# The MLP of a streaming encoder layer computed by Strassen's block scheme, with quadrant sums on GpSimd

## Chip, cores and metric

The kernel runs on one core of a Trainium2 chip. The metric is the device time of one launch in microseconds (us). All arrays are float32. Every large matrix product is made of three fp32r passes: an operand is split into a rounded part (hi) and the rest (lo), and hi·hi, hi·lo and lo·hi are summed.

## The reference, cut to what matters

One layer over 576 tokens (512 of a prompt, 64 of a sample), model width 2048, MLP width 8192:

```
h = LN0(x)
z = h @ w_in;  o = concat(window attention, forgetting attention)
h = LN1(alpha*h + o @ w_o)
h = LN2(alpha*h + relu(h @ w_up)^2 @ w_down)
y = h + sigmoid(h @ w_pg + b_pg) * (p @ w_pe)
```

## The kernel before, in words

Activations lie with features on the 128 partitions and the 576 tokens in the free dimension: 16 feature tiles of 128x576 (KT = 16). `x_hi` and `x_lo` hold the split input of the current product, `acc` the residual sum. Weights come from DRAM as a stream of units of 128x1024 through a ring of four slots: SyncE fetches (`w_raw`), ScalarE rounds (`w_hi`, L700), VectorE subtracts (`w_lo`, L1020). `Ahead` says how far these splits run ahead of the work around them. TensorE does six matmuls of 128 rows by 288 columns for a 128x128 block of weights (`products`, L354): three passes, each for the two halves of the tokens. A tile of the up projection (16 blocks) is 96 matmuls, a tile of a down step (4 blocks) 24.

The MLP has 16 blocks of 512 hidden features (FF_BLOCKS). For a block `up` makes 4 hidden tiles, ScalarE takes relu, VectorE squares and splits them (`hidden`), and `down` adds 16 output tiles onto `acc` from PSUM (`residual`, L1316). The order is up(0), then up(k+1) and down(k) for 15 blocks, then the last down. up(0) is a `quad`: its four tiles run side by side while LN1 is still handing out feature tiles (`ln_apply`: VectorE subtracts the mean and multiplies by the root, L1085 and L1087, ScalarE applies gain and bias and rounds, VectorE makes `x_lo`, L1093). In the last down VectorE also centres and sums for LN2 (L1030, L1036, L1039) as each tile of `acc` comes. After it `p @ w_pe` (16 tiles, `pe_out`) fills TensorE while LN2's moments are worked out, then LN2's `ln_apply` and the gate product (`T_PG`) with `y` as its output.

GpSimd makes its own part of the attention stage (products with the cosine, L1465, duplicates of keys and queries, L1448) and issues its DMAs; in the MLP it does nothing. All engines follow an order written out by hand, with semaphores.

## Time and profile before

| | |
|---|---|
| median of 3 runs | 2939.48 us (2939.46 to 2941.07) |
| the profiled execution | 2940.1 us, its span 2938.5 us |
| TensorE matmul busy | 2829.5 us (96%) |
| VectorE / ScalarE / GpSimd busy | 1244.3 / 857.7 / 120.7 us |
| granted TensorE clock, mean | 0.985 of 2.4 GHz |
| moved by DMA | 230.77 MB, mean 79 GB/s |

The busy share is that of the whole span; a granted clock of 1.00 is the level of 2.4 GHz, 0.50 that of 1.2 GHz. GpSimd is called POOL in the rows, VectorE DVE, ScalarE ACT, TensorE PE (PEld for its weight loads), SyncE SP.

### The profile page before, as it was taken

What the parts mean: (1) busy time and instruction counts of PE and PEld (TensorE: products, weight loads), DVE (VectorE), ACT (ScalarE), POOL (GpSimd) and SP (SyncE); (2) the same over time, 40 slices, a digit from 0 to 9 for tenths busy, and PEclk for the clock granted to TensorE, in tenths of its full rate; (3) what the DMA queues carried; (4) which work ended last, traced back from release to release, by engine and by line L of the source; (5) the groups of instructions that cost most, each with busy time, mean ns of one, the idle gap of its engine ahead of it and who ended that gap; (6) DMA issues with size and microseconds to landing.
All of it is one profiled execution on the core that took longest, in us unless ns stands there. A gap on an engine that the chain in (4) does not pass through costs nothing.

```text
span 2938.5 us, 51013 instructions
## 1 busy us (share of the span) xinstructions
PE 2829.5 (96%) x21021; PEld 2756.2 (94%) x21021; DVE 1244.3 (42%) x1759; ACT 857.7 (29%) x1377; POOL 120.7 (4%) x190
## 2 busy tenths in 40 slices
PE   7799999999899889999999999999999999998998
PEld 6688899999899889999999999999999999997998
DVE  7544444434644373334333333333333333355732
ACT  4344343433522162212221221221122212213511
POOL 0200121111100000000000000000000000000000
PEclk9899999999999989999999999999999999999999
DMA  4111122222222222222222222222222222221231
GB/s 167 47 36 31 57 85 79 74 72 81 63 60 77 72 69 91 80 87 82 84 80 86 87 83 87 87 76 87 87 79 87 80 87 85 81 75 62 89 111 53
DMA packets 65273, 230.77 MB, mean 79 GB/s; under 512 B 9280, under 2 KB 10176, under 8 KB 64576
## 3 DMA queue, kind: packets, MB, share of 16 engines
q1 hardware_dynamic: 57312, 211.31, 22.6%
q0 software_dynamic: 6160, 15.41, 1.6%
q8 instruction: 164, 2.69, 0.4%
q10 hardware_dynamic: 1616, 1.18, 0.1%
q14 instruction: 21, 0.17, 0.0%
HBM read 217.71 MB, written 10.16 MB: 78 GB/s over the span
## 4 chain that ended last, share of the span: by engine, by line
PE 92%; DVE 3%; issue 2%; ACT 2%; DMA 1%; ACTq 0%; DVEq 0%; POOL 0%; POOLq 0%
PE tile L354 81%; PE misc L519 3%; PE misc L354 3%; PE misc L499 1%; PE misc L463 1%; PE misc L462 1%; ACT w_hi L700 1%; DMA sv<-in_swa_cv 1%; DVE stat L1102 0%; PE misc L502 0%; PE misc L441 0%; PE misc L467 0%; PE tile L553 0%; DVE st L1036 0%; DVE acc L1030 0%
## 5 line engine op out<-in xcount | busy, mean ns | idle before, releaser
L354 PE MATMUL tile<-x_hi,w_hi 128*128 128x288 f32 (+1 forms) x4000 | 881.0, 302 | 27.4 <-DVE x_lo L1093 12.7
L354 PE MATMUL tile<-x_hi,w_lo 128*128 128x288 f32 (+1 forms) x4000 | 856.6, 296 | 0.0
L354 PE MATMUL tile<-x_lo,w_hi 128*128 128x288 f32 (+1 forms) x4000 | 855.9, 296 | 0.0
L354 PEld LDWEIGHTS tile<-x_hi,w_hi 128*128 128x128 f32 (+1 forms) x4000 | 639.9, 189 | 54.6 <-issue 43.8
L354 PEld LDWEIGHTS tile<-x_lo,w_hi 128*128 128x128 f32 (+1 forms) x4000 | 643.4, 189 | 1.1
L354 PEld LDWEIGHTS tile<-x_hi,w_lo 128*128 128x128 f32 (+1 forms) x4000 | 643.3, 189 | 1.2
L700 ACT ACTIVATE w_hi<-w_raw 128x1024 fp32r<-128x1024 f32 x394 | 406.4, 1053 | 621.9 <-PE tile L354 605.1
L1020 DVE TENSOR_TENSOR w_lo<-w_raw,w_hi 128x1024 fp32r<-128x1024 f32 x394 | 474.4, 1222 | 204.5 <-ACT w_hi L700 204.5
L354 PE MATMUL tile<-hid_hi,w_hi 128*128 128x288 f32 x2048 | 437.2, 295 | 8.0 <-DVE acc L1316 8.0
L354 PE MATMUL tile<-hid_lo,w_hi 128*128 128x288 f32 x2048 | 437.3, 294 | 0.0
L354 PE MATMUL tile<-hid_hi,w_lo 128*128 128x288 f32 x2048 | 434.4, 293 | 0.0
L1316 DVE TENSOR_TENSOR acc<-acc,tile 128x576 f32<-128x576 f32 x256 | 193.0, 754 | 410.8 <-PE tile L354 410.7
L354 PEld LDWEIGHTS tile<-hid_hi,w_hi 128*128 128x128 f32 x2048 | 326.1, 187 | 9.1 <-DVE w_lo L1020 9.0
L354 PEld LDWEIGHTS tile<-hid_hi,w_lo 128*128 128x128 f32 x2048 | 327.6, 188 | 0.0
L354 PEld LDWEIGHTS tile<-hid_lo,w_hi 128*128 128x128 f32 x2048 | 327.0, 188 | 0.0
L1348 DVE TENSOR_TENSOR st<-st 128x576 f32<-128x576 f32 x64 | 48.5, 759 | 511.2 <-ACT st L948 510.9
L948 ACT ACTIVATE st<-tile 128x576 f32<-128x576 f32 x62 | 40.5, 653 | 562.2 <-PE tile L354 562.2
L1102 DVE TENSOR_REDUCE stat<-misc 128x1 f32<-128x257 f32 (+7 forms) x160 | 73.9, 462 | 187.5 <-PE misc L467 107.2
L749 ACT ACTIVATE f_p<-misc,stat 128x128 f32<-128x128 f32 (+2 forms) x80 | 45.7, 571 | 166.4 <-DVE stat L1102 166.4
L1569 POOL DMA_DIRECT2D out_y<-st x16 | 8.7, 543 | 1854.7 <-DVE st L1413 1841.7
L1350 DVE TENSOR_TENSOR hid_lo<-st,hid_hi 128x576 fp32r<-128x576 f32 x64 | 48.5, 759 | 48.2 <-ACT hid_hi L700 48.2
L749 ACT ACTIVATE s_p<-misc,stat 128x129 f32<-128x129 f32 (+2 forms) x80 | 35.6, 444 | 110.2 <-DVE stat L1102 110.2
(216 smaller groups left out, 1951.7 us busy)
## 6 DMA issues: line engine op xcount, KB each, us to landing
w_raw<-in_w SPq DMA_DIRECT2D x394, 512.0 KB, 3.5
acc<-in_x SPq DMA_DIRECT2D x4, 1152.0 KB, 9.4
out_y<-st POOLq DMA_DIRECT2D x16, 288.0 KB, 2.6
out_fox_v<-v_t POOLq DMA_DIRECT2D x8, 288.0 KB, 2.4
out_fox_k<-k_t POOLq DMA_DIRECT2D x8, 288.0 KB, 2.4
c_t<-in_ck POOLq DMA_DIRECT2D x8, 256.0 KB, 3.0
c_v<-in_cv POOLq DMA_DIRECT2D x8, 256.0 KB, 3.0
p_raw<-in_p POOLq DMA_DIRECT2D x1, 576.0 KB, 4.1
```

The costliest lines, as they stand in the source:

```text
L354: ins = nc.tensor.matmul(dst[:, h, :], w, x[:, h * HALF:(h + 1) * HALF], start=first and a == 0, stop=last and a == 2)
L462: nc.tensor.matmul(dst, q1[:, head, lhs], ka[:, head, key:key + width], start=True, stop=False)
L463: last = nc.tensor.matmul(dst, qb[:, head, lhs], kb[:, head, key:key + width], start=False, stop=mask is None)
L519: ins = nc.tensor.matmul(dst, vt[0:keys, at, 64 * head:64 * head + 64], pt[0:keys, s % 2, width * k:width * k + width], start=k == 0, stop ...
L700: return nc.scalar.activation(out, in_, func, scale=scale)
L749: nc.scalar.activation(p[:, j % 4, 0:width], scores_ps[:, at:at + width], ACT.Exp, bias=stat[:, s, 0:1], scale=1.0, accum_out=stat[:, s, 1 ...
L948: nc.scalar.activation(halves(WK), tile_ps(n), ACT.Relu).then_inc(tile_free[n % 2], 1)
L1020: V.tensor_tensor(w_lo[:, u % RING, :], w_raw[:, u % RING, :], w_hi[:, u % RING, :], ALU.subtract)\
L1102: V.reduce_max(stat[:, j % 3, 0:1], scores_ps[:, at:at + width], AX, negate=True).then_inc(negmax, 1)
L1316: V.tensor_tensor(halves(d), halves(d), tile_ps(n), ALU.add).then_inc(tile_free[n % 2], 1)
L1348: V.tensor_tensor(WK2, WK, WK, ALU.mult).then_inc(hsq_done, 1)
L1350: V.tensor_tensor(hid_lo[:, m // 4 % 2, m % 4, :], WK2, hid_hi[:, m // 4 % 2, m % 4, :], ALU.subtract)\
```

## The change

Block 0 of the up projection stays as it is. All other MLP products are made by Winograd's form of Strassen's scheme: a product of a 2x2 block matrix of weights with a 2x2 block matrix of activations takes 7 products of blocks in place of 8.

- **Batches.** An up batch makes 2 hidden tiles (128 features each, 30 batches); its weights are four quadrants of 128x1024, its activations the 2x2 blocks (upper or lower 8 feature tiles) x (first or second 288 tokens). A down batch (32) takes 4 pairs of hidden tiles (a chunk, 8 in all) onto a quarter of the outputs. Each batch is 7 products in the order P1, P2, P6, P5, P7, P3, P4 of 24 matmuls of 288 columns. Products that add up to a result share a PSUM bank, and a bank is read out between them (`take`, `take_down`), so P6, P7, P3 and P4 wait for the readout of the product two before.
- **Weights.** SyncE loads quadrants into two sets of four buffers (`quadrant`; for a down batch sixteen DMAs of 512-byte pieces). GpSimd makes four sums of 128x1024 in place for each batch (`weight_sum`). Each of the 7 operands is rounded by ScalarE (`operand_hi`) and split by VectorE (`operand_lo`) into three pairs of buffers, two products ahead.
- **Activations.** For the up batches four sums for each pair of feature tiles are made by GpSimd (`temps`) while LN1 is applied, and split. Each pair of hidden tiles is squared, four sums are made of it by VectorE (`hidden_temps`), seven blocks are rounded and split (`operands_hi`, `operands_lo`, 128x2016) and written to DRAM (`hidden_out`). The down batches load them back by chunks (`chunk_in`). The residual h is written to DRAM after LN1 (`h_out`) and loaded back for the down batches.
- **LN2.** The centring and summing in the last down goes. After the last product TensorE transposes `acc` (`ln_group`, 20 groups) in between the tiles of `p @ w_pe`, and VectorE takes statistics from PSUM as in LN0.
- The LNs work in place in `acc`; the gate stage adds onto `acc` and stores from it.

Each engine walks through the products in slots: in slot g TensorE does product g, ScalarE and VectorE read out product g-1 and prepare operand g+2, GpSimd makes the sum for g+3. The core of the diff:

```diff
+FF_PAIRS = 2 * FF_BLOCKS
+UPS = FF_PAIRS - FIRST_PAIR
+CHUNKS = 8
+DOWNS = 4 * CHUNKS
...
+P1, P2, P6, P5, P7, P3, P4 = range(7)
+PRODUCTS = 7 * BATCHES
+SOURCE = {P1: 0, P2: 1, P6: 0, P5: 2, P7: 2, P3: 1, P4: 3}
+SUMS_NEEDED = {P1: 0, P2: 0, P6: 2, P5: 1, P7: 3, P3: 4, P4: 0}
+SAVED = {P1: 0, P2: 1, P3: 2, P6: 3, P5: 4, P7: 5, P4: 6}
...
+        def up_banks(n):
+            return tiles_ps[1][:, n % 2, 0:HALF], tiles_ps[0][:, 0, 0:HALF], tiles_ps[0][:, 1, 0:HALF]
+        def down_banks(n):
+            return misc_halves(1024 * (n % 2)), tiles_ps[0][:, :, 0:HALF], tiles_ps[1][:, :, 0:HALF]
+        def bank_of(n, s):
+            return (up_banks(n) if n < UPS else down_banks(n))[1 if s == P2 else 2 if s in (P5, P3) else 0]
...
+            def quadrant(n, q):
+                dst = raw[n % 2][q]
+                if n < UPS:
+                    v = n + FIRST_PAIR
+                    u = U_MLP - 8 + 16 * (v // 2) + 4 * (v % 2) + q
+                    sp.dma_start(dst[:, :], t["w"][u:u + 1].rearrange("o p c -> p (o c)")).then_inc(raw_landed[n % 2][q], 16)
+                    return
...
+                for b in range(2):
+                    k = 2 * c + b
+                    u = U_MLP + 16 + 16 * k if k < FF_BLOCKS - 1 else U_MLP + 8 + 16 * k
+                    dst_ = dst.rearrange("p (r b t c) -> p r b t c", r=2, b=2, t=2)
+                    for r in range(2):
+                        src_ = t["w"][u + 2 * bb + r].rearrange("p (t q h c) -> p t q h c", t=2, q=2, h=2)
+                        sp.dma_start(dst_[:, r, b], src_[:, :, par, row, :]).then_inc(raw_landed[n % 2][q], 16)
...
+            for n in range(2, BATCHES):
+                sp.wait_ge(op_ready, 7 * (n - 2) + 6)
+                for q in range(3):
+                    quadrant(n, q)
+                sp.wait_ge(op_ready, 7 * (n - 2) + 7)
+                quadrant(n, 3)
...
-            def down_unit(n, u, hs, i=None, dn=0, du=0, between=None):
-                pe.wait_ge(w_split, lin(RING + u + 1, i, du))
...
+            def block_product(dst, hi, lo, bh, bl, first, last):
+                for a, (w, b) in enumerate(((hi, bh), (hi, bl), (lo, bh))):
+                    ins = nc.tensor.matmul(dst, w, b, start=first and a == 0, stop=last and a == 2, skip_group_check=True)
+                return ins
...
+                if s in (P6, P7, P3, P4):
+                    pe.wait_ge(evac[{P6: P1, P7: P6, P3: P5, P4: P7}[s]], n + 1)
...
+            def product(g):
+                n, s = batch_of(g)
+                dst, slot = bank_of(n, s), g % 3
+                fresh = s in (P1, P2, P5)
+                pe.wait_ge(op_ready, g + 1)
+                if n < UPS:
+                    up_free(n, s)
+                    for k in range(8):
+                        if n == 0 and s == P6:
+                            pe.wait_ge(temp_ready, k + 1)
+                        cut = slice(128 * k, 128 * k + 128)
+                        ins = block_product(dst, o_hi[slot][:, cut], o_lo[slot][:, cut], *up_operand(s, k),
+                                            fresh and k == 0, k == 7)
+                else:
+                    c, bb = (n - UPS) // 4, (n - UPS) % 4
+                    down_free(n, s)
+                    if bb == 0:
+                        pe.wait_ge(dop_landed[s][c % 2], 16 * (c // 2 + 1))
+                    for r in range(2):
+                        for k in range(4):
+                            cut = slice(512 * r + 128 * k, 512 * r + 128 * k + 128)
+                            at = 4 * (c % 2) + k
+                            ins = block_product(dst[:, r, :], o_hi[slot][:, cut], o_lo[slot][:, cut],
+                                                dop[:, REGION[s], 0, at, :], dop[:, REGION[s], 1, at, :],
+                                                fresh and k == 0, k == 3)
+                ins.then_inc(prod_done, 1)
...
+            def ln_group(i):
+                q, tt = i // 5, i % 5
+                n = token_count(tt)
+                if i >= 4:
+                    pe.wait_ge(st_taken, 20 + i - 3)
+                for k in range(4):
+                    ins = nc.tensor.transpose(misc[0:n, 512 * (i % 4) + 128 * k:512 * (i % 4) + 128 * k + 128],
+                                              acc[:, 4 * q + k, 128 * tt:128 * tt + n], ident[:, :])
...
+            def operand_hi(g):
+                n, s = batch_of(g)
+                act.wait_ge(raw_landed[n % 2][SOURCE[s]], raw_count(n))
+                if SUMS_NEEDED[s]:
+                    act.wait_ge(sum_done, 4 * n + SUMS_NEEDED[s])
+                operand_free(act, g)
+                copy(o_hi[g % 3][:, :], raw[n % 2][SOURCE[s]][:, :]).then_inc(op_hi_done, 1)
...
+            def squares(v, blk):
+                nc.scalar.activation(f_blk[:, 0:4, :], blk[:, :, :], ACT.Square).then_inc(square_done, 1)
...
+            def mlp_slot(g):
+                if 0 < g <= LAST_UP:
+                    take(*batch_of(g - 1))
+                if g + 2 < PRODUCTS:
+                    operand_hi(g + 2)
+                if g < 0 or g >= LAST_UP + 7:
+                    return
+                n, s = batch_of(g)
+                if s == 0:
+                    if n:
+                        hidden(n - 1)
+                    else:
+                        hidden_first(0, c_blk)
+                        squares(0, c_blk)
+                        hidden_first(1, c_two)
+                if s == 2:
+                    operands_hi(n + FIRST_PAIR - 1 if n else 0)
...
+            def operand_lo(g):
+                n, s = batch_of(g)
+                dve.wait_ge(op_hi_done, g + 1)
+                V.tensor_tensor(o_lo[g % 3][:, :], raw[n % 2][SOURCE[s]][:, :], o_hi[g % 3][:, :], ALU.subtract)\
+                    .then_inc(op_ready, 1)
...
+                V.tensor_tensor(c_blk[:, k, :], c_blk[:, k, :], bank_of(n, s), ALU.add).then_inc(evac[s], 1)
...
+                if c == 0 and s in (P1, P6, P5, P4):
+                    V.scalar_tensor_tensor(dst, dst, ALPHA, bank_of(n, s), ALU.mult, ALU.add).then_inc(down_evac, 1)
+                else:
+                    V.tensor_tensor(dst, dst, bank_of(n, s), ALU.add).then_inc(down_evac, 1)
...
+            def hidden_temps(v):
+                b12, b11, b21, b22, t2, t1, t3, t4 = (f_blk[:, k, :] for k in range(8))
+                dve.wait_ge(square_done, v + 1)
+                if v:
+                    dve.wait_ge(f_ready, v)
+                V.tensor_tensor(t1, b12, b11, ALU.subtract).then_inc(f_made, 1)
+                V.tensor_tensor(t3, b22, b12, ALU.subtract).then_inc(f_made, 1)
+                dve.wait_ge(f_made, 4 * v + 1)
+                V.tensor_tensor(t2, b22, t1, ALU.subtract).then_inc(f_made, 1)
+                dve.wait_ge(f_made, 4 * v + 3)
+                V.tensor_tensor(t4, b21, t2, ALU.subtract).then_inc(f_made, 1)
+            def operands_lo(v):
+                dve.wait_ge(f_hi_done, v + 1)
+                V.tensor_tensor(staging(x_lo), f_blk[:, 1:8, :], staging(x_hi), ALU.subtract).then_inc(f_ready, 1)
...
+            def mlp_slot(g):
+                if g > 0:
+                    n, s = batch_of(g - 1)
+                    if n < UPS:
+                        take(n, s)
+                    else:
+                        take_down(n, s)
+                if g + 2 < PRODUCTS:
+                    operand_lo(g + 2)
+                if g < 0 or g >= LAST_UP + 7:
+                    return
+                n, s = batch_of(g)
+                v = n + FIRST_PAIR - 1 if n else 0
+                if s == 1:
+                    hidden_temps(v)
+                if s == 4:
+                    operands_lo(v)
...
+            def temps(k):
+                b11, b12 = acc[:, k, 0:HALF], acc[:, k, HALF:TOK]
+                b21, b22 = acc[:, 8 + k, 0:HALF], acc[:, 8 + k, HALF:TOK]
+                t2, t1, t3, t4 = (t_f[:, k, j, 1, :] for j in range(4))
+                pool.wait_ge(ln_h, KT + 8 + k + 1)
+                if k >= 6:
+                    pool.wait_ge(h_saved[k - 6], 16)
+                    pool.wait_ge(x_ready, 2 + 2 * KT + 8)
+                    pool.wait_ge(temp_made, 4 * k)
+                P.tensor_tensor(t1, b12, b11, ALU.subtract).then_inc(temp_made, 1)
+                P.tensor_tensor(t3, b22, b12, ALU.subtract).then_inc(temp_made, 1)
+                pool.wait_ge(temp_made, 4 * k + 2)
+                P.tensor_tensor(t2, b22, t1, ALU.subtract).then_inc(temp_made, 1)
+                pool.wait_ge(temp_made, 4 * k + 3)
+                P.tensor_tensor(t4, b21, t2, ALU.subtract).then_inc(temp_made, 1)
...
+            def hidden_out(v):
+                pool.wait_ge(f_ready, v + 1)
+                if v:
+                    pool.wait_ge(hid_saved, 32 * v)
+                for hl, x in enumerate((x_hi, x_lo)):
+                    pool.dma_start(hid_saved_at[:, :, hl, v, :].rearrange("j p c -> p j c"), staging(x).bitcast(f32))\
+                        .then_inc(hid_saved, 16)
+            def chunk_in(c, s):
+                pool.dma_start(dop[:, REGION[s], :, 4 * (c % 2):4 * (c % 2) + 4, :].bitcast(f32),
+                               hid_saved_at[SAVED[s], :, :, 4 * c:4 * c + 4, :]).then_inc(dop_landed[s][c % 2], 16)
...
+            def weight_sum(g):
+                n, s = batch_of(g)
+                r11, r12, r21, r22 = raw[n % 2]
+                landed = raw_landed[n % 2]
+                if s == P2:
+                    pool.wait_ge(landed[2], raw_count(n))
+                    pool.wait_ge(landed[3], raw_count(n))
+                    P.tensor_tensor(r21[:, :], r21[:, :], r22[:, :], ALU.add).then_inc(sum_done, 1)
+                if s == P6:
+                    pool.wait_ge(op_ready, 7 * n + P1 + 1)
+                    pool.wait_ge(sum_done, 4 * n + 1)
+                    P.tensor_tensor(r11[:, :], r21[:, :], r11[:, :], ALU.subtract).then_inc(sum_done, 1)
+                if s == P7:
+                    pool.wait_ge(op_ready, 7 * n + P5 + 1)
+                    pool.wait_ge(sum_done, 4 * n + 2)
+                    P.tensor_tensor(r21[:, :], r22[:, :], r11[:, :], ALU.subtract).then_inc(sum_done, 1)
+                if s == P3:
+                    pool.wait_ge(op_ready, 7 * n + P2 + 1)
+                    pool.wait_ge(landed[1], raw_count(n))
+                    pool.wait_ge(sum_done, 4 * n + 2)
+                    P.tensor_tensor(r12[:, :], r12[:, :], r11[:, :], ALU.subtract).then_inc(sum_done, 1)
...
+            def pool_slot(g):
+                if g + 3 < PRODUCTS:
+                    weight_sum(g + 3)
+                n, s = batch_of(g)
+                if g < 0:
+                    return
+                if n <= UPS and s == 5:
+                    hidden_out(n + FIRST_PAIR - 1 if n else 0)
+                if n == 1 and s == 1:
+                    hidden_out(1)
+                if g == LAST_UP - 1:
+                    pool.wait_ge(prod_done, g)
+                    chunk_in(0, P1)
+                    chunk_in(0, P2)
+                if g == LAST_UP:
+                    pool.wait_ge(prod_done, g)
+                    acc_in(0, 0, 4)
+                    for k in (P6, P5, P7):
+                        chunk_in(0, k)
+                if g == LAST_UP + 5:
+                    chunk_one()
+                if g == LAST_UP + 6:
+                    for k in range(7):
+                        chunk_in(1, k)
+                c, bb = (n - UPS) // 4, (n - UPS) % 4
...
```

## Rows read from the trace of the kernel before

**Rows 1.** The page's parts 1, 2 and 4.

```profile
PE 2829.5 (96%) x21021; PEld 2756.2 (94%) x21021; DVE 1244.3 (42%) x1759; ACT 857.7 (29%) x1377; POOL 120.7 (4%) x190
PEclk9899999999999989999999999999999999999999
...
PE 92%; DVE 3%; issue 2%; ACT 2%; DMA 1%; ACTq 0%; DVEq 0%; POOL 0%; POOLq 0%
```

**Rows 2.** By stretch: PE, PEld (then DVE, ACT, POOL) busy, clock, DMA share, GB/s.

```profile
1093.60:2613.90 1520.30, 1520.30 (x11517) 1520.30 (x11516) 1.00 0.26 84
...
2630.00:2680.00 50.00, 39.51 (x288) 38.05 (x287) 39.42 (x55) 13.94 (x18) 0.00 (x0) 1.00 0.21 64
```

**Rows 3.** Groups by form: busy, mean ns of one, idle before.

```profile
L1020 DVE TENSOR_TENSOR w_lo<-w_raw,w_hi 128x1024 fp32r<-128x1024 f32 x394 | 474.4, 1222 | 204.5 <-ACT w_hi L700 204.5
L1316 DVE TENSOR_TENSOR acc<-acc,tile 128x576 f32<-128x576 f32 x256 | 193.0, 754 | 410.8 <-PE tile L354 410.7
L700 ACT ACTIVATE w_hi<-w_raw 128x1024 fp32r<-128x1024 f32 x394 | 406.4, 1053 | 621.9 <-PE tile L354 605.1 <-DMA rows_c<-acc 10.8 <-PE misc L354 5.2
L700 ACT ACTIVATE p_hi<-p_raw 128x1152 fp32r<-128x1152 f32 x1 | 1.2, 1153 | 0.0
L700 ACT ACTIVATE f_pt<-misc 128x320 f32<-128x320 f32 x16 | 7.0, 438 | 33.9 <-PE misc L502 33.9
```

**Rows 4.** The same view, GpSimd: its arithmetic and DMA requests.

```profile
L1465 POOL TENSOR_TENSOR k_rot<-z_t,cos_t 128x576 f32<-128x576 f32 x1 | 1.4, 1431 | 10.8 <-ACT z_t L700 10.8
L1448 POOL CAST fq<-fq 64x576 fp32r<-64x576 f32 x16 | 10.7, 666 | 92.4 <-ACT fq L700 91.2 <-POOL fq L1448 1.0
L1448 POOL CAST sk<-sk 64x128 fp32r<-64x128 f32 x2 | 0.9, 446 | 72.4 <-ACT sk L700 72.3
L1540 POOL DMA_DIRECT2D fc<-rows_c x16 | 8.1, 505 | 1.0 <-issue 0.2
L1530 POOL DMA_DIRECT2D out_fox_v<-v_t x8 | 4.4, 547 | 136.6 <-ACT v_t L700 117.9 <-issue 18.8
```

**Rows 5.** Timeline of VectorE and GpSimd side by side: start, us, engine.

```profile
367.75 0.75 DVE L1137 SCALAR_TENSOR_TENSOR fk<-k_t,fk 64x576 fp32r<-64x576 f32 x1 [5.36 <-ACT fk L700]
367.83 1.20 POOL L1448 CAST fk<-fk 64x576 fp32r<-64x576 f32 x1
368.54 1.11 DVE L1137 SCALAR_TENSOR_TENSOR fk<-k_t,fk 64x576 fp32r<-64x576 f32 x1
...
141.41 1.62 POOL L1465 TENSOR_TENSOR rot<-z_t,cos_t 128x576 f32<-128x576 f32 x1 [3.56 <-ACT z_t L700]
141.88 1.27 DVE L1110 TENSOR_SCALAR s_p<-s_p,stat 128x193 f32<-128x193 f32 x1
```

**Rows 6.** TensorE's timeline where the quad ends and the next tile begins.

```profile
1088.72 0.42 PE L354 MATMUL misc<-x_hi,w_lo 128*128 128x288 f32 x2
1091.91 0.85 PE L354 MATMUL tile<-x_hi,w_hi 128*128 128x288 f32 x2 [2.77 <-ACT st L948]
1092.56 0.68 PE L354 MATMUL tile<-x_lo,w_hi 128*128 128x288 f32 x2
1094.92 0.42 PE L354 MATMUL tile<-x_hi,w_hi 128*128 128x288 f32 x2
```

**Rows 7.** VectorE's timeline near the end of LN1's application.

```profile
1052.46 0.76 DVE L1087 TENSOR_TENSOR acc<-acc,st 128x576 f32<-128x576 f32 x1
...
1074.81 0.76 DVE L1093 TENSOR_TENSOR x_lo<-st,x_hi 128x576 fp32r<-128x576 f32 x1 [1.30 <-ACT x_hi L700]
```

**Rows 8.** TensorE's timeline after the last down, and before the gate.

```profile
2676.77 0.29 PE L354 MATMUL tile<-p_hi,w_hi 128*128 128x288 f32 x1
...
2722.34 3.22 PE tile L354 x12
```

**Rows 9.** LN0: its transposes on TensorE, VectorE's statistics.

```profile
15.65 1.91 PE L415 MATMUL misc<-ident_f,acc 128*128 128x128 f32 x16
...
L1047 DVE BATCH_NORM_STATS2 bst<-tile 128x6 f32<-128x512 f32 x10 | 6.6, 685 | 7.8 <-PE tile L415 7.7
```

More of the change, by code:

```diff
@@ L784, in _ @@
             ln_mean(0)
-            ln_apply(0, 0, acc, False, U_KV)
+            ln_apply(0, 0, U_KV)
             def window(dst, src, n):
@@ L1570, in _, with h_out @@
-            with pool.Fori(0, 8) as i:
-                for j in range(2):
-                    store(T_PG + j, i)
+            def h_out(q):
+                pool.wait_ge(ln_h, KT + 4 * q + 4)
+                pool.dma_start(h_at[:, 4 * q:4 * q + 4, :], acc[:, 4 * q:4 * q + 4, :]).then_inc(h_saved[q], 16)
+            def temps(k):
[13 more added lines that the diff above has]
+                P.tensor_tensor(t4, b21, t2, ALU.subtract).then_inc(temp_made, 1)
```

574 lines of the change are left out of this document (350 added, 224 removed).

## The prediction

> **What bounds the kernel now.** I read the page's parts 1, 2 and 4 first: TensorE is busy 96% of the span, the chain that ended last is TensorE for 92% of it, and the granted clock stands at 2.4 GHz nearly throughout [rows 1]. Then the busy time by stretch. From 1093.6 to 2613.9 us, 15 of the 16 up and down blocks, TensorE has no idle time: 11,517 matmuls in 1520.3 us, 0.1320 us for one of 288 columns. DMA has 0.26 of its engines busy there at 84 GB/s. In the last down VectorE is busy 39.4 of 50 us and TensorE 39.5: there VectorE sets the pace [rows 2]. So a matmul less in the MLP is worth 0.132 us, as long as the others keep up with 24 matmuls, 3.17 us, for a product, and 7 × 3.17 = 22.2 us for a batch.
>
> **Matmuls.** Before, 16 blocks of 768: 12,288. After, 384 (block 0's up) + 30 × 168 + 32 × 168 = 10,800. Saved: 1,488 × 0.132 = **196.4 us**. The price of one is taken as unchanged: same 288 columns, same three passes; that 24 in a row now go into one PSUM bank, where the halves alternated, has no row. I give it 0, since the weight loads already lie under the matmuls [rows 1].
>
> **The last down.** Its matmuls begin at 2613.9 and end at 2676.8 [rows 2, 8]: 62.9 us for 384, which at 0.132 take 50.7. LN2's centring and sums leave it: **-12.2 us**.
>
> **Prices for the rest.** ScalarE: 1.05 us for 1024 columns, 1.15 for 1152, 0.44 for 320 from PSUM [rows 3]; so 0.4 for a readout of 288, and 1.9 for 2016. VectorE: 0.75 for 576 and 1.22 for 1024 columns [rows 3], 1.05 ns a column: 0.45 for 288, 2.25 for 2016; queued ones overlap by 0.1. GpSimd's subtraction of 1024 columns has no row. The nearest is 128x576 in 1.43 us: by proportion 2.54. Its casts of 128 and 576 columns take 0.45 and 0.67 [rows 4], a fixed part of 0.38, which gives 0.38 + 1024 × 1.82 ns = 2.25. I take 2.4. The Trainium skill (GPSIMD Engine Reference, Instruction dispatch) puts a two-input loop at about 2.5 cycles an element, 2.1 us at 1.2 GHz before fixed costs: my value with 0.3 for them.
>
> **VectorE against GpSimd.** By sums alone all fit in 22.2 us. GpSimd: 4 × 2.4 = 9.6. VectorE in an up batch: 7 × 1.15 + 1.7 (`hidden_temps`) + 2.25 + 3 × 0.45 = 13.4; in a down batch 7 × 1.15 + 7 × 0.75 = 13.3. ScalarE in an up batch: 7 × 1.05 + 4 × 0.4 + 2 × 1.15 + 1.9 = 13.2. But the two don't run side by side. VectorE's instruction with two SBUF inputs and GpSimd's cast that began 0.08 us behind it took turns: the cast lasted 1.20 us, not 0.67, VectorE's next 1.11, not 0.75; and a VectorE instruction that began inside GpSimd's product of 1.62 us lasted until that had ended [rows 4, 5]. The operand splits, `hidden_temps` and `operands_lo` all have two SBUF inputs; the readouts have one. The Trainium skill (SBUF — State Buffer, Who interferes with whom) says the same of every such pair: the loser blocks for the whole instruction. With that rule an up batch comes out as in the next paragraph, without it at 22.2.
>
> **The up batch, from the end of P1 (T = 0).** ScalarE comes out of relu and square at 0.7, reads P1 out (1.1), rounds P5's operand (2.1); VectorE splits it (3.3). Now GpSimd's sum for P7 starts, and VectorE's four `hidden_temps` are next in its queue. They alternate: behind one or two temps the sum for P7 holds the port to about 6.0, then a temp, then the sum for P3 to 8.7, then a temp. If t4, which waits for t2, gets in before the next batch's first sum, the temps are done at 9.2; if not, at 11.6. ScalarE, in order, has rounded P7's operand (7.1), waits for the temps, does `operands_hi` (1.9) and only then reads P6 out: 11.5 or 13.9. VectorE splits P7's operand by 12.4 or 13.2. TensorE would start P7 at 3 × 3.17 = 9.5; it starts at 12.5 or 14.1. Behind it nothing more is lost: P3's and P4's operands and the readouts of P5 and P7 are there when wanted, to 0.1 us. With VectorE's queue served first (temps done at 4.9, sums at 7.3 and 9.8) P7 starts at 11.0 and P3 is late by 0.9 more. So an up batch costs 22.2 + 3.0 or 4.6; bounds 0 and 6.3 (below). I take the middle, 3.8: 30 × 3.8 = **+114 us**. It is the largest term behind the first and the least certain.
>
> **The down batch.** No `hidden_temps`, no `operands_hi`. P7's sum 2.4 to 4.8, its rounding to 5.9, P3's sum holds the port to 7.3, P7's split to 8.4, readout of P6 9.2: before 9.5. The next batch's first sum holds the port to 10.8, P3's split 11.9, readout of P5 12.6: before 12.7. It fits with nothing to spare; 0 to 0.3 late, 32 × 0.15 = **+5 us** (0 to 30). Transfers: 2 MB of weights and 2.06 MB of operands in 22.2 us are 183 GB/s, by proportion 0.57 of the engines [rows 2]; weights are asked for more than 15 us ahead. I hold them hidden, the 512-byte pieces too; if each cost three times its share, they would not be.
>
> **LN1 and the first batch.** At 1052.5 VectorE has normalised half the tiles, at 1074.8 it has made the last `x_lo` [rows 7]: 22 us of two-input work, to which five temp splits of 1.36 come. GpSimd's 32 subtractions of 288 columns (0.7 to 0.9 each, some 0.6 on the port) fall into the same stretch: 22 + 7 + 19 = 48, so 1101. Behind the temps GpSimd makes the first batch's two sums (4.8); ScalarE, in order, rounds that operand (1.05) before it reads the quad's tiles out (0.8), which frees P1's bank: 1107.7, where the next tile began at 1091.9. The wait of 2.8 us before cost a stretch at 0.68 us a pair instead of 0.42 [rows 6], some 1.7 us; a longer one costs as much again. With the first batch's second pair of hidden tiles: **+20 us** (8 to 35).
>
> **From up to down.** Chunk 0's first operands are asked for one product ahead: 1.18 MB each is 3.7 us at the rate of [rows 2], longer than a product. P3's and P4's must wait until the last hidden tiles have been split (five products on), written and landed. Estimate **+12 us** once (5 to 20).
>
> **Tail.** Before, 45.6 us from the first `p @ w_pe` matmul to the gate's first [rows 8]. After: 2.1 for the last readout and split, 10 tiles of 1.6 with 8 transposes of 0.12 [rows 9] = 25.5, two more 3.2, broadcast 3.4, four tiles 6.4, then mean, gain and split 6.5: 47.1. The statistics, 20 × 0.69 = 13.7, lie under these. **+1.5 us** (-3 to +6). `h_out`, the p load, stores from `acc` and the in-place LNs: 0, under TensorE's work; the gate's last steps are the same.
>
> **Sum.** -196.4 - 12.2 + 5 + 20 + 12 + 1.5 = -170.1 without the port's price; +114 gives -56.1. Against the profiled execution's 2940.1 (span 2938.5; the median of the runs is 0.6 less): **2884 us**. The point of no gain is 170.1 / 30 = 5.7 us more per up batch.
>
> **The rivals.**
> - *The port costs nothing here.* Casts and a scaling showed the blocking, no subtraction on both sides did [rows 5]; or the order of grants favours VectorE and the 9.5 us are held. 2940 - 170 = 2770.
> - *The clock falls in every up batch* (the other side). A wait of 2.8 us was followed by a stretch at 1.2 GHz [rows 6]; waits of up to 4.6 us before each P7 could do it 30 times. At 4.6 + 1.7 a batch: 30 × 6.3 = 189, so 2959. For it: the size of the wait; against it: a wait of 3.0 is just the size of the known one. It decides from 5.7 us a batch.
> - *GpSimd's DMA requests.* 128 rows cost it 0.55 us, 4 rows 0.51 [rows 4]: by that slope the 896 pieces of each `hidden_out` request cost 0.8. If the cost went with the pieces, 7 × 0.55 = 3.8, twice per up batch, the sum for P6 would come some 5 us late: 2884 + 150, about 3030.
> - *The down batches slip too*: P3's chain late by 2 us in each: 2884 + 64 = 2948.
>
> **Chances.** My forecast 0.56 (its own range 2850 to 2925), no port cost 0.15, clock 0.15, requests 0.07, down batches 0.07. The range for 8 in 10 is 2770 to 2965. A difference under 0.2% (6 us) can't be told from none here. Faster: 0.55 + 0.15 + 0.04 of the rest = 0.74; same 0.05; slower 0.21.
>
> **What would show it.** TensorE's matmuls in the MLP about 1,490 fewer at 0.132; in up batches one wait before P7, released by ScalarE's readout, of 3 to 4.6 us and a period of 25 to 27; down batches at 22.2 to 22.5 with TensorE busy throughout; GpSimd's sums longer than 2.4 us and VectorE's splits longer than 1.22 where they meet; a gap of some 10 us between quad and P1, and one before chunk 0's P3. It is wrong if sums and splits overlap at their own lengths, if the granted clock shows 0.5 in every batch, or if a matmul into one bank costs more than 0.132.

## The result: 1.8% slower, and the profile after

The changed kernel takes **2992.35 us** (median of 4 runs, 2990.32 to 2995.29), the kernel before 2939.47 (4 runs, 2936.20 to 2941.07): a ratio of 1.018, 95% interval 1.016 to 1.020. The prediction had 2884 us with a range of 2770 to 2965, so the time lies outside it, on the other side of no change. The profiled execution took 2995.3 us by itself, its span 2993.7; the sums below are made against that.

The page's parts 1, 2 and 4 of the changed kernel, for [rows 1]:

```profile
PE 2723.3 (91%) x19589; PEld 2641.3 (88%) x19589; DVE 1834.5 (61%) x1998; ACT 1132.7 (38%) x1633; POOL 899.6 (30%) x597
PE   7799999999899877888888888859999999999898
PEclk8899999999999888999999999989999999999999
...
PE 67%; DVE 12%; issue 9%; ACT 6%; POOL 3%; DMA 2%; ACTq 0%; DVEq 0%; POOLq 0%
```

TensorE has 1,432 matmuls fewer and was busy for 106 us less, yet the span is 55 us longer. TensorE's slices of the up batches show 8 where all was 9; its share of the chain fell from 92% to 67%. Now the stretches of the changed kernel, for [rows 2] (busy us of PE, PEld, DVE, ACT, POOL, then clock, DMA share, GB/s): the up batches and the down batches.

```profile
1109.60:1971.80 862.20, 734.59 (x5040) 728.18 (x5040) 622.17 (x455) 376.98 (x425) 362.74 (x184) 0.91 0.40 145
1971.80:2728.80 757.00, 723.16 (x5377) 720.67 (x5376) 540.05 (x452) 242.14 (x228) 363.68 (x187) 0.98 0.58 187
```

An up batch takes 862.2 / 30 = 28.74 us in the mean: 29.4 and 36.7 for batches 0 and 1, 28.43 for each of the other 28. Of the 28.74 4.25 are idle (862.2 - 734.6, over 30), and the 168 matmuls take 24.49, where 0.132 each would make 22.18: the granted clock is 0.91 there. The stages side by side, in us:

```
stage                              forecast   measured   difference
end of last quad stage to P1       +20        +17.7        -2.3
30 up batches                      779.3      862.2       +82.9
  of it: TensorE idle              30 x 3.8   30 x 4.25   +13.5
  of it: slower matmuls            0          30 x 2.31   +69.3
32 down batches and transition     726.6      757.0       +30.4
tail, up to the gate               47.1       48.9         +1.8
gate and rest                      217.8      217.6        -0.2
```

The differences make +112.6; with the 2884 forecast, and 1.3 us that the separate terms of the sum and the stages' own lengths differ by, that is the 2995.3.

Batch 1 stands out, and its cause is another. ScalarE can round a pair of hidden tiles only when the pair before has been written to DRAM, and here the pairs follow each other closely: it waited 6.11 and 6.55 us for such writes, and TensorE 3.86 us before P6 and 5.58 before P7. Experiment 1, without the sums, has it too: its batch 1 takes 35.8 us.

One up batch of the changed kernel around the wait for P7's operand, VectorE, GpSimd, ScalarE and TensorE (start us, us, engine):

```profile
1409.00 1.23 DVE L1628 TENSOR_TENSOR o_lo<-raw,o_hi 128x1024 fp32r<-128x1024 f32 x1 [2.48 <-ACT o_hi L911]
1410.14 0.45 DVE L1662 TENSOR_TENSOR f_blk<-f_blk 128x288 f32<-128x288 f32 x1
1410.51 2.66 DVE L1663 TENSOR_TENSOR f_blk<-f_blk 128x288 f32<-128x288 f32 x1
1413.09 2.66 DVE L1665 TENSOR_TENSOR f_blk<-f_blk 128x288 f32<-128x288 f32 x1
1415.79 2.50 DVE L1667 TENSOR_TENSOR f_blk<-f_blk 128x288 f32<-128x288 f32 x1
...
1410.31 2.55 POOL L1925 TENSOR_TENSOR raw<-raw,raw 128x1024 f32<-128x1024 f32 x1 [7.90 <-DVE o_lo L1628]
1412.82 2.62 POOL L1930 TENSOR_TENSOR raw<-raw,raw 128x1024 f32<-128x1024 f32 x1
1415.40 2.57 POOL L1917 TENSOR_TENSOR raw<-raw,raw 128x1024 f32<-128x1024 f32 x1
...
1418.31 1.88 ACT L911 ACTIVATE x_hi<-f_blk 128x2016 fp32r<-128x2016 f32 x1 [4.31 <-DVE f_blk L1667]
1420.10 0.39 ACT L911 ACTIVATE c_blk<-tile 128x288 f32<-128x288 f32 x1
...
1420.64 0.50 PE L539 MATMUL tile<-t_r,o_hi 128*128 128x288 f32 x2 [4.11 <-ACT c_blk L911]
1420.98 0.29 PE L539 MATMUL tile<-t_r,o_lo 128*128 128x288 f32 x1
1421.11 0.62 PE L539 MATMUL tile<-t_r,o_hi 128*128 128x288 f32 x2
1421.53 0.44 PE L539 MATMUL tile<-t_r,o_lo 128*128 128x288 f32 x1
1421.77 0.68 PE L539 MATMUL tile<-t_r,o_hi 128*128 128x288 f32 x2
```

The two engines take turns. A temp alone lasts 0.45 us. The first gets in ahead of GpSimd's sum; each of the next three starts 0.2 to 0.4 us behind a sum, lasts until that sum has ended, and the next sum has meanwhile started. The temps are done at 1418.3, where four at 0.45 would be at 1412. ScalarE, in order, waits 4.31 for them, rounds 2016 columns, and only then reads out the bank that P7 writes: 4.11 us idle. Soon after, three matmuls take 0.72 us, not 0.40 (from 1421.77): 1.2 GHz where it had been 2.4. The record's clock falls this way for 3.4 to 6.8 us in every up batch.

### The profile page after: what moved, and what is told of

Read it like the earlier page. It is cut to its first block, busy times and chain, and to the rows that moved or that the text cites. A ratio compares the mean times of both kernels' runs of the same rounds, so it can differ in the third digit from the quotient of the medians.

```text
span 2993.7 us, 48521 instructions
## 1 busy us (share of the span) xinstructions
PE 2723.3 (91%) x19589; PEld 2641.3 (88%) x19589; DVE 1834.5 (61%) x1998; ACT 1132.7 (38%) x1633; POOL 899.6 (30%) x597
## 3 DMA queue, kind: packets, MB, share of 16 engines
q10 hardware_dynamic: 1616, 1.18, 0.1%
## 4 chain that ended last, share of the span: by engine, by line
PE 67%; DVE 12%; issue 9%; ACT 6%; POOL 3%; DMA 2%; ACTq 0%; DVEq 0%; POOLq 0%
PE tile L497 28%; PE tile L539 18%; PE misc L539 11%; PE misc L739 3%; DVE f_blk L1665 3%; DVE f_blk L1663 3%; DVE f_blk L1667 2%; PE misc L497 2%; ACT o_hi L911 2%; ACT f_blk L1186 1%; PE misc L719 1%; ACT c_blk L1214 1%; POOL raw L1925 1%; PE misc L683 1%; DVE o_lo L1628 1%
## 5 line engine op out<-in xcount | busy, mean ns | idle before, releaser
L1628 DVE TENSOR_TENSOR o_lo<-raw,o_hi 128x1024 fp32r<-128x1024 f32 x434 | 661.9, 1525 | 308.3 <-ACT o_hi L911 307.1
L911 ACT ACTIVATE o_hi<-raw 128x1024 fp32r<-128x1024 f32 x434 | 459.5, 1059 | 791.4 <-PE tile L539 287.5
L539 PE MATMUL tile<-t_r,o_hi 128*128 128x288 f32 x1920 | 437.7, 324 | 127.6 <-ACT c_blk L911 127.6
L497 PE MATMUL tile<-x_hi,w_hi 128*128 128x288 f32 (+1 forms) x2080 | 473.9, 310 | 29.4 <-DVE x_lo L1368 18.8
L539 PEld LDWEIGHTS tile<-t_r,o_hi 128*128 128x128 f32 x1920 | 351.0, 215 | 133.9 <-DVE o_lo L1628 128.1
L497 PE MATMUL tile<-x_hi,w_lo 128*128 128x288 f32 (+1 forms) x2080 | 449.6, 298 | 0.0
L497 PE MATMUL tile<-x_lo,w_hi 128*128 128x288 f32 (+1 forms) x2080 | 448.2, 297 | 0.0
L539 PE MATMUL misc<-dop,o_hi 128*128 128x288 f32 x2048 | 414.5, 297 | 12.4 <-DMA dop<-hid_operands 10.0
L539 PEld LDWEIGHTS misc<-dop,o_hi 128*128 128x128 f32 x2048 | 329.4, 188 | 14.3 <-issue 14.3
L539 PE MATMUL tile<-dop,o_hi 128*128 128x288 f32 x1536 | 311.8, 297 | 21.4 <-DMA dop<-hid_operands 20.4
```

The lines of the kernel that those rows point to most:

```text
L497: ins = nc.tensor.matmul(dst[:, h, :], w, x[:, h * HALF:(h + 1) * HALF], start=first and a == 0, stop=last and a == 2)
L539: ins = nc.tensor.matmul(dst, w, b, start=first and a == 0, stop=last and a == 2, skip_group_check=True)
L911: return nc.scalar.activation(out, in_, func, scale=scale)
L1628: V.tensor_tensor(o_lo[g % 3][:, :], raw[n % 2][SOURCE[s]][:, :], o_hi[g % 3][:, :], ALU.subtract)\
```

## The experiments

All are edits of the changed kernel, with one run each unless a range is given; the kernel before ran beside them at 2940.5 to 2941.4 us. Times of one and the same kernel lie up to 10 us apart (experiment 9), so differences of that size rest on the trace.

**1. No quadrant sums.** GpSimd's four sums are left out (the semaphore is only counted up), so four of seven products use plain quadrants in place of sums.

```diff
-  P.tensor_tensor(r21[:, :], r21[:, :], r22[:, :], ALU.add).then_inc(sum_done, 1)
+  pool.sem_inc(sum_done, 1)        # so for all four
```

> Leaves out GpSimd's four sums of weight quadrants in every batch (the semaphores are still counted up; the operands are then plain quadrants). Theory (VectorE's two-input instructions and GpSimd's sums exclude each other): the up batch falls from 28.4 us to 22.2 to 22.6, the granted clock stays at 1.00, P7 doesn't wait; 30 x 6 us and some 5 at the first product less, so about 2805 us. Rival (ScalarE's hand-written order alone makes P7 late): P7 still waits 1 us or more in each batch, over 2900 us. The down batches stay at 22.5 by both.

Measured 2800.68 us, an up batch (from batch 2 on) 22.21. This stretch of it has no idle TensorE and the full clock:

```profile
1300.00:1700.00 400.00, 400.00 (x3028) 400.00 (x3027) 239.80 (x271) 227.22 (x253) 34.71 (x36) 1.00 0.52 189
```

So without the sums nothing else holds up a batch behind the first two: not ScalarE's order, not GpSimd's requests, not the transfers.

**2. Temps ahead of the sums.** The sum for P7 waits until the four temps are made.

```diff
   if s == P7:
       pool.wait_ge(sum_done, 4 * n + 2)
+      if n <= UPS:
+          pool.wait_ge(f_made, 4 * (n + FIRST_PAIR - 1 if n else 0) + 4)
```

> One wait more: GpSimd's sum for P7 in an up batch waits until VectorE's four hidden temps are made. Theory (the alternation, not the amount of work, is the harm): temps done 1.7 us after the split of P5's operand, P7 late by 1.5 and P3 by 0.9 us, batch 24.7, no fall of the clock, about 2881 us. Rival (the port is simply full): the waits move elsewhere and the batch stays at 26 to 28 us, 2940 or more.

Measured 2904.66 us: faster than the kernel before, with every sum made. A batch takes 25.24 us. VectorE and GpSimd of it:

```profile
1407.48 0.45 DVE L1662 TENSOR_TENSOR f_blk<-f_blk 128x288 f32<-128x288 f32 x1
1407.85 0.45 DVE L1663 TENSOR_TENSOR f_blk<-f_blk 128x288 f32<-128x288 f32 x1
1408.22 0.45 DVE L1665 TENSOR_TENSOR f_blk<-f_blk 128x288 f32<-128x288 f32 x1
1408.71 0.46 DVE L1667 TENSOR_TENSOR f_blk<-f_blk 128x288 f32<-128x288 f32 x1
...
1409.34 2.40 POOL L1927 TENSOR_TENSOR raw<-raw,raw 128x1024 f32<-128x1024 f32 x1 [7.87 <-DVE f_blk L1667]
```

The same instructions, 1.7 us in all in place of 8.2. One wait more on the engine that had time made the kernel 88 us faster. What is left is that the sum for P7 itself now starts late, and P7 waits 1.3 to 2.3 us for its split. The time is 24 us over what was expected: the clock, which was to stay up, fell in 11 of the 28 batches behind the first two.

**3. ScalarE's rounding of the hidden operands a slot later**, behind the readout of P6.

```diff
-                if s == 2:
+                if s == 3:
                     operands_hi(
```

> ScalarE rounds the hidden operands (2016 columns) one slot later, behind the readout of P6. Theory (port): P6 is read out in time, but the split of P7's operand stands behind the temps on VectorE and is done at 13.2 us after P1's end, so P7 still waits 3.7 us and the clock still falls; batch 27.5 to 28.4, 2965 to 2992 us. Rival (ScalarE's order is the cause): the wait before P7 goes, batch 22.5, about 2815 us.

Measured 2960.46 us, batch 27.31, P7's wait 3.3 to 3.5 us, now for VectorE's split; the temps still last 2.66, 2.66 and 2.50. ScalarE's order is worth 32 us, less than a fifth of what the sums cost: with the readout out of the way the same turns hold P7's split. The time is 5 us under the range expected.

**4. Twenty matmuls more ahead of P7** (into a bank that nobody reads), to keep TensorE busy through the wait.

> Twenty extra matmuls of 288 columns (2.6 us, result unused, another bank) on TensorE between P5 and P7 of each up batch but the first, inside the wait of 4.1 to 4.4 us. Theory (a wait over some 3 us costs a stretch at 1.2 GHz, 1.7 us of TensorE's time per batch): clock at 1.00 through the up batches, batch 26.7, about 2942 us. Rival (the clock falls for another reason, or the wait itself is what follows from it): unchanged, 2992 us or up to 2.6 us a batch more.

Measured 3027.56 us. It doesn't test that: they stood behind the wait for P7's operand, so the engine was idle for 3.3 us first. In 18 of 29 batches the clock then fell and the twenty took 4.1 to 5.2 us, in 11 it didn't and they took 2.9. So a wait of 3.3 us can bring the fall and doesn't have to. Experiment 7 puts them ahead of the wait.

**5. The sum for P3 ahead of the sum for P7.** This takes one sum out from between the temps.

```diff
-SUMS_NEEDED = {P1: 0, P2: 0, P6: 2, P5: 1, P7: 3, P3: 4, P4: 0}
+SUMS_NEEDED = {P1: 0, P2: 0, P6: 2, P5: 1, P7: 4, P3: 3, P4: 0}
-  if s == P3:      # in weight_sum; the block for P7 now stands behind it
+  if s == P5:
```

> Here GpSimd makes the sum for P3 before the sum for P7. The sum for P3 still meets the four temps of VectorE, but the sum for P7 comes one request later. Port theory: one fewer of GpSimd's four operations stands between the temps, so they are done sooner and P7's operand comes about 1.5 us earlier: P7 waits about 2.6 us in place of 4.1 to 4.4, an up batch takes about 24.9 us if the clock stays up at this wait (as it did in the run with the temps first, at 1.8 to 2.1 us), and the time is about 2888 us. Rival (the wait's length is set by ScalarE's or PE's order, not by how many sums fall between the temps): batch 28.4 us and 2992 us as before.

Measured 2900.05 us, batch 25.34, P7's wait 2.2. Two temps are held now, not three (2.65, 2.65, then 0.46). It is 12 us over what was expected; here too the clock fell in 11 of 28 batches.

**6. The same, and the next batch's first sum held until P7's operand is made.**

```diff
   if s == P2:
+      if 1 <= n <= UPS + 1:
+          pool.wait_ge(op_ready, 7 * (n - 1) + P7 + 1)
```

> The sum for P3 before the sum for P7, and the first sum for the next batch held until P7's operand is there. All four sums are still made. Port theory: no GpSimd sum lies between the temps and P7's operand any more, so the wait falls to some tenths of a us, the clock stays up, an up batch takes 22.3 to 22.8 us and the time is about 2815 us. Rival (GpSimd can't make four sums of 2.5 us and its requests in what is left of a batch, and a product waits for a sum): a new wait of PE on GpSimd of 1 to 3 us a batch, 2840 to 2900 us.

Measured 2834.97 us, batch 23.03, clock 1.00, P7's wait 0.4 (7.1 us in 17 batches). One temp of four is still held. It gives back 157 of the 192 us that leaving the sums out does, and makes them all. Its batch is 0.2 us over the top of what was expected, its time 20 us over. The splits show something that the prediction's turns don't have (a split on VectorE, and the sum that GpSimd made directly behind its request of 0.99 us at 1212.28):

```profile
1212.66 4.14 DVE L1628 TENSOR_TENSOR o_lo<-raw,o_hi 128x1024 fp32r<-128x1024 f32 x1
...
1213.25 2.46 POOL L1923 TENSOR_TENSOR raw<-raw,raw 128x1024 f32<-128x1024 f32 x1
```

The split began inside the request, 0.59 us ahead of the sum, and was held all the same until the sum had ended. All 27 such splits between 1180 and 1790 us last 3.9 to 4.2 us. In the changed kernel seven began there inside a request with no sum directly behind it and took their own 1.23 each. So a request alone did not hold them, and being first by 0.6 us did not help where a sum stood right behind it; why is not shown.

**7. Twenty matmuls more, ahead of the wait.**

```diff
+  if 1 <= n < UPS and s == P7:
+      for _ in range(20):
+          nc.tensor.matmul(misc[:, 1536:1536 + HALF], x_hi[:, 8, 0:128], x_hi[:, 9, 0:HALF],
+                           start=True, stop=True)
   pe.wait_ge(op_ready, g + 1)
```

> Twenty matmuls into a bank of their own, whose result nobody reads, stand ahead of the wait for P7's operand in batches 1 to 29. They last about 2.6 us and lie inside a wait of 4.1 to 4.4 us, so they add nothing to it and shorten TensorE's idle stretch to under 2 us. Clock theory (1.7 us of the 6.2 us a batch is matmuls at the lower level after the idle stretch): the granted clock stays near 1.00 in the up phase, a batch takes about 26.7 us, and the time is about 2942 us, though the kernel does more work. Rival (the lower clock costs nothing here, the batch is set by the other engines): 2992 us or later.

Measured 2954.54 us, batch 26.91. TensorE's timeline of it at one P7:

```profile
1403.60 2.80 PE L593 MATMUL misc<-x_hi 128*128 128x288 f32 x20
1408.17 0.50 PE L539 MATMUL tile<-t_r,o_hi 128*128 128x288 f32 x2 [1.77 <-ACT c_blk L915]
1408.51 0.29 PE L539 MATMUL tile<-t_r,o_lo 128*128 128x288 f32 x1
1408.63 0.42 PE L539 MATMUL tile<-t_r,o_hi 128*128 128x288 f32 x2
```

P7 starts no earlier than it did (2.8 + 1.77 make 4.6 us, 0.2 more than between the same matmuls of the changed kernel), but the matmuls behind it take 0.40 us for three at once, and 580 matmuls whose result nobody reads made the kernel 38 us faster. That is the price of the clock, shown by itself. The clock still fell in 2 of the 28 batches behind the first two, and the time is 12 us over what was expected.

**8. The last hidden pair made in the last up batch's own slots** (temps, rounding, split and GpSimd's write, which all fell into the first down batch).

```diff
-  if s == 1:
+  if s == (1 if n < UPS else 0):
       hidden_temps(v)
...
-  if n <= UPS and s == 5:
+  if n < UPS and s == 5:
       hidden_out(n + FIRST_PAIR - 1)
   if g == LAST_UP:
...
       for k in (P6, P5, P7):
           chunk_in(0, k)
+      hidden_out(n + FIRST_PAIR - 1)
-  if g == LAST_UP + 5:
+  if g == LAST_UP + 2:
       chunk_one()
```

> The last up batch's hidden values (temps, operands and GpSimd's requests for them) are made in its own last slots in place of the first slots of the first down batch. Theory (VectorE's read-out of the first down product waits 12.3 us for the h rows and holds the last temps, so P3 of the first down batch waits 20.4 us for a transfer): P3's wait falls to 3 us or less and the time to 2970 to 2975 us. Rival (the transfer is late for another reason, a queue behind other requests): the 20 us stay somewhere in the first down batch and the time is within 5 us of 2992.

Measured 2979.81 us: 12.5 less, not 17 to 22. P3's wait fell from 20.37 to 9.66, not to 3. The write of the last pair was asked for at 1979.5 and was there at 1998.3, 19 us later, since the transfers of five products' operands and the h rows stood ahead of it in the queue. Theory and rival had each been half right.

**9. All of it** (6 and 8, and ScalarE reads the first hidden pair ahead of rounding the second operand).

> Together: the sum for P3 first and the next batch's first sum held until P7's operand is there (alone 2835.0 us), the last hidden pair made in the last up batch's slots (alone 12.5 us less than the changed kernel), and ScalarE reads the first hidden pair out ahead of rounding the second operand. If the parts add up: 2835 - 12.5 - 3 to 5 = 2817 to 2820 us, 0.958 of the kernel before. If they don't (the transfers at the transition, at nearly 400 GB/s for 25 us, only start sooner and last as long), 2830 to 2835.

Measured **2823.77 us** (4 runs, 2818.70 to 2828.65), ratio to the kernel before 0.960, interval 0.958 to 0.962. That is 4 us over what the parts add up to (2817 to 2820) and under the 2830 to 2835 of the other guess.

**10. As 9, with the last pair's write ahead of P5's and P7's operands.**

> As e9_all, but the last hidden pair is written out ahead of the transfers of P5's and P7's operands for the first down batch. Theory: with the last hidden pair made early, P3 of the first down batch still waits (9.7 us alone) because that write stands behind five operand transfers of 1.18 MB and the h rows in one queue; with two of them behind it, it lands some 6 us sooner, P3's wait falls to 3 to 5 us and the time by 4 to 6 us against e9_all. Rival (the sum of the bytes sets the end, whatever their order): P5 or P7 waits in P3's place, and the time is within 2 us of e9_all.

Measured 2828.79 us (4 runs, 2826.03 to 2829.78), ratio 0.962, interval 0.960 to 0.963: not faster than 9. P3's wait fell from 9.91 to 5.50, as expected, and another came. GpSimd's, VectorE's and TensorE's lines of it, in the third down batch:

```profile
1887.86 2.34 POOL L1922 TENSOR_TENSOR raw<-raw,raw 128x1024 f32<-128x1024 f32 x1 [20.18 <-DMA raw<-in_w]
1893.85 2.43 DVE L1631 TENSOR_TENSOR o_lo<-raw,o_hi 128x1024 fp32r<-128x1024 f32 x1 [11.91 <-ACT o_hi L911]
1897.09 0.82 PE L539 MATMUL misc<-dop,o_hi 128*128 128x288 f32 x2 [9.97 <-DVE acc L1655]
```

Now the weights come late: GpSimd's sum waits for them, and P6 behind it 9.97 us. From 1815 to 1885 the DMA engines are full here and in 9, at 394 and 388 GB/s in the mean. So the rival's cause fits: whatever goes first, something else waits for them. Its details did not hold (P5 or P7 would wait, the time lie within 2 us of 9: it is 5 us longer, with ranges that overlap).

**11. Temps with one operand** (each a scaling by 0.5, so the hidden values are not the scheme's).

```diff
-  V.tensor_tensor(t1, b12, b11, ALU.subtract).then_inc(f_made, 1)
+  V.tensor_scalar(t1, b12, 0.5, None, ALU.mult).then_inc(f_made, 1)     # so for all four
```

> The changed kernel, but VectorE's four hidden temps are scalings of one operand each in place of subtractions of two; so the hidden values are not the scheme's. Same number of instructions, columns and waits, GpSimd's sums all there. Theory (what takes turns is instructions with two SBUF inputs on both engines): the temps take their own 0.45 us between the sums, P7 waits 0 to 1 us, the clock stays up, and the time is 2810 to 2840 us. Rival (any VectorE instruction that meets a GpSimd sum is held): temps still 2.5 us, batch 28.4, 2992 us.

Measured 2965.70 us, batch 27.56, so near the rival's numbers (28.4 and 2992) and far from the theory's. VectorE and GpSimd of it:

```profile
1401.31 0.30 DVE L1662 TENSOR_SCALAR f_blk<-f_blk 128x288 f32<-128x288 f32 x1
1401.53 2.51 DVE L1663 TENSOR_SCALAR f_blk<-f_blk 128x288 f32<-128x288 f32 x1
1403.95 2.51 DVE L1665 TENSOR_SCALAR f_blk<-f_blk 128x288 f32<-128x288 f32 x1
...
1401.47 2.40 POOL L1925 TENSOR_TENSOR raw<-raw,raw 128x1024 f32<-128x1024 f32 x1 [7.43 <-DVE o_lo L1628]
...
1418.91 2.46 POOL L1921 TENSOR_TENSOR raw<-raw,raw 128x1024 f32<-128x1024 f32 x1
1419.41 0.46 DVE L1638 TENSOR_TENSOR c_blk<-c_blk,tile 128x288 f32<-128x288 f32 x1 [0.82 <-PE tile L539]
1420.56 1.90 DVE L1628 TENSOR_TENSOR o_lo<-raw,o_hi 128x1024 fp32r<-128x1024 f32 x1 [0.70 <-ACT o_hi L911]
```

"Two SBUF inputs" was too narrow. A scaling of one SBUF operand, which alone takes 0.30 us (faster than the 0.45 of a subtraction), is held for the whole of a sum as well. [Rows 5] already had such a case: the 1.27 us instruction is a TENSOR_SCALAR. But the readout at 1419.41, with one operand in PSUM, ran inside a sum in its own 0.46 us, and the split behind it, two SBUF operands, was held until that sum had ended. The Trainium skill (SBUF — State Buffer, Who interferes with whom) says that such scalings and copies can enter a two-port mode, in which they contend with GpSimd; the 2.51 us agree.

**12. Temps with one operand in PSUM**, from a bank that no product uses (the hidden values again not the scheme's).

```diff
-  V.tensor_tensor(t1, b12, b11, ALU.subtract).then_inc(f_made, 1)
+  V.tensor_tensor(t1, b12, misc[:, 1536:1536 + HALF], ALU.subtract).then_inc(f_made, 1)     # so for all four
```

> The changed kernel, but each of VectorE's four hidden temps subtracts a PSUM operand (a bank that no product uses) from an SBUF operand, as the readouts do, in place of two SBUF operands; so the hidden values are not the scheme's. Same instructions, columns and waits, GpSimd's sums all there. With scalings of one operand (run before) the temps were still held, 2.5 us each, but alone they took 0.30 us, not 0.45: another form of instruction. Theory (a readout that began inside a GpSimd sum took its own 0.46 us, so one SBUF and one PSUM operand is not held): temps 0.45 us each between the sums, P7 waits 0 to 1 us, batch 22.3 to 23.1 us, clock up, 2805 to 2840 us. Rival (every VectorE instruction that writes SBUF in this place is held): temps 2.5 us, batch 27.5 to 28.4 us, 2965 to 2992 us.

Measured 2848.87 us, batch 23.45:

```profile
1410.68 0.45 DVE L1662 TENSOR_TENSOR f_blk<-f_blk,misc 128x288 f32<-128x288 f32 x1
1411.04 0.45 DVE L1663 TENSOR_TENSOR f_blk<-f_blk,misc 128x288 f32<-128x288 f32 x1
1411.41 0.45 DVE L1665 TENSOR_TENSOR f_blk<-f_blk,misc 128x288 f32<-128x288 f32 x1
1411.89 0.45 DVE L1667 TENSOR_TENSOR f_blk<-f_blk,misc 128x288 f32<-128x288 f32 x1
...
1410.84 2.39 POOL L1925 TENSOR_TENSOR raw<-raw,raw 128x1024 f32<-128x1024 f32 x1 [6.19 <-DVE o_lo L1628]
```

Three temps lie inside a sum and none is longer. Same engine, operation, columns, waits and place in the queue; only where one operand lies differs, and 143 us of the kernel's time go with it. This settles the mechanism of the temps. The time is 9 us over the range expected: the splits still meet sums, and P7 waits for one by up to 0.6 us.

## Why the prediction was wrong, point by point

**The up batch's price is the step that failed**: +114 us (30 × 3.8) was forecast, 30 × 6.56 = 197 was paid. Of this 9 us are the first two batches' own (28.74 against 28.43, 30 times), which the prediction had under its term for the quad and the first batch; an ordinary batch cost 28.43 - 22.18 = 6.25. Its mechanism of the wait was right to the row: alternation of temps and sums, three sums between, ScalarE's rounding, then the readout of P6, P7 starting 13.6 after P1's end where 12.5 or 14.1 had been worked out. The idle time itself was missed by only 0.3 us in an ordinary batch (4.1 against 3.8). What was left out of the sum is what follows an idle stretch: the term had no clock in it, at 2.2 us a batch, though the prediction's rivals priced it at 1.7 us a time and gave it 0.15. It was no rival but part of the same event, and the prediction's own sign of being wrong, a granted clock of 0.5 in every batch, came. From windows of 400 us inside the up batches, per batch in us (idle is the period times TensorE's idle share; "over" is the busy time less 22.2, and in run 7 less 2.8 for the twenty as well):

```
run               period   TensorE idle     over   clock
1  no sums        22.21    0.0              0.0    1.00
6  swap and wait  23.03    0.4              0.4    1.00
7  twenty ahead   26.91    1.6              0.3    1.00
2  temps first    25.24    1.9              1.2    0.97
5  swap           25.34    2.2              0.9    0.97
3  round later    27.31    3.2              1.9    0.94
11 one operand    27.56    3.4              2.0    0.93
changed kernel    28.43    4.1              2.2    0.92
```

The loss is small where the clock stayed up and 1.9 to 2.2 us where it fell each time; in between it does not follow the wait alone (run 5 waits longer than run 2 and loses less). Run 7, whose P7 comes as late as that of the changed kernel, has the full clock and 0.3. So the prediction's grounds against the clock rival, "a wait of 3.0 is just the size of the known one", argued for it: the known one had cost a fall [rows 6], and here even some waits of 1.8 us did. That rival's own price, 6.3 us a batch, is what an ordinary batch cost; its time, 2959 us, was short by the 30 us of the down stage and the first two batches.

**The transition** was forecast at +12 us and took 36: 757.0 less 32 batches of 22.54. The stretches of the changed kernel, with the DMA's share and GB/s at the end of each row:

```profile
1970.00:1975.00 5.00, 1.93 (x15) 1.70 (x13) 3.32 (x2) 3.00 (x4) 5.00 (x7) 0.91 1.05 334
1975.00:1980.00 5.00, 0.00 (x0) 0.00 (x0) 0.00 (x0) 0.57 (x1) 0.04 (x1) 0.50 1.02 372
1980.00:1985.00 5.00, 4.44 (x20) 4.47 (x21) 0.00 (x0) 0.00 (x0) 0.00 (x0) 0.56 1.04 411
1985.00:1990.00 5.00, 3.90 (x30) 3.66 (x28) 3.09 (x4) 1.06 (x1) 1.10 (x1) 1.00 1.02 392
1990.00:1995.00 5.00, 4.73 (x35) 4.68 (x36) 4.97 (x4) 1.25 (x2) 3.98 (x2) 1.00 1.04 396
```

And the chain of its waits there (start us, us, what):

```profile
1972.35 14.47 DMA acc<-h_rows
...
1989.17 2.54 DVE f_blk L1663
1991.71 2.59 DVE f_blk L1665
...
2002.82 2.26 DVE x_lo L1672
...
2006.50 8.23 DMA hid_operands<-x_lo
...
2015.02 5.98 DMA dop<-hid_operands
2021.14 3.94 PE tile L539 x15
```

The prediction took one transfer of 1.18 MB at 3.7 us. But five of them and the h rows, 7.1 MB, are asked for within 4.2 us, with weights beside them; the engines stand full for 25 us at 334 to 411 GB/s. The h rows took 14.5 us, VectorE stood behind them for 12.33, and behind it in its queue were the last pair's temps, and so the write, the read back and P3 (20.37 us). The Trainium skill (Perfetto Trace Analysis, the note on HBM use above 100%) gives some 435 GB/s for the 16 engines together as a lone core's ceiling; the rows come close to it. Experiment 8 took the queueing on VectorE out and won 12.5 us; what it left, 7.7 and 9.7 us of waiting, is put down to the bytes: experiment 10 changed their order and gained nothing, but fewer bytes were not tried.

**Confirmed.** *Quad to P1*: P1 started at 1109.6 where 1107.7 had been worked out, after a wait of 11.35 for the readout. With the 9 us of the first two batches the term is 27 against 20, inside its 8 to 35. *Down batches*: 22.54 us against 22.35; 3.20 a product (0.1333 a matmul) in experiment 1, so of the 0.36 us over 22.18 some 0.2 are dearer matmuls and the rest short waits. That so many in a row go into one bank isn't the reason: the up batches of experiment 1 do it too, at 0.1321 (400.00 us, 3028 matmuls). What is stays open. *GpSimd*: sums 2.40 us alone, as taken, and longer where they meet VectorE's work, 2.55 to 3.5. Its requests of 896 pieces took 0.95 to 1.0, not 0.8, which cost nothing. *Tail*: 48.9 us from the last down product to the gate against 47.1; the 2.1 ahead of p were 2.07, the rest 46.8 against 45.0. The rivals of no port cost and of GpSimd's requests fell; that of down batches late by 2 us each did too. **"ScalarE's readout releases P7"**, right in the changed kernel, isn't the cause: experiment 3 moved it and the split took its place.

**A rule of the prediction that was mended**: not only two SBUF operands hold the port (experiment 11).

The 0.4 us of busy time over 22.2 in run 6, at a clock of 1.00, are mostly a matter of counting: a matmul's record lasts 0.29 us while the next starts 0.13 behind it, so the last one before each stop is counted busy 0.16 us longer. From P5's last start to P7's first it is 0.57 us more than 0.13, of which 0.41 count as idle. What is left, under 0.3 us, is open. Each stop in the other rows of the table is counted in the same way.

## What to carry to other kernels

Before work goes to GpSimd, look for what VectorE has to do in the same microseconds with all its operands in SBUF: short instructions pay most, since each waits for a whole long one, and the cure is an order (one wait on GpSimd was worth 88 us, two orders 157), or an operand in PSUM, not less work. A wait of some 2 us and more on TensorE that comes back in every batch is to be priced with the slower matmuls that follow it, about half as much again here, as part of the same term and not as a separate chance. Where a phase begins with loads that had all been waiting for it, add up their bytes and divide by the full rate; a single transfer's time says nothing of the sixth.
